# First mixer: where the compression's narrow products stand among the products of the last projected block

**Profiler page.** How to read it: one execution, slowest core, us unless ns; L and a number is a source line. 1 busy time by engine, 2 the same in 40 slices (tenths; PEclk the granted TensorE clock), 3 DMA queues, 4 the chain that set the end, 5 groups by cost and what they waited for, 6 DMA issues and landing times. The chain is left out here.

```text
span 1376.9 us, 19313 instructions
## 1 busy us (share of the span) xinstructions
PE 1320.4 (96%) x7309; PEld 1100.6 (80%) x7309; DVE 811.3 (59%) x1207; ACT 651.1 (47%) x944; POOL 250.6 (18%) x335
## 2 busy tenths in 40 slices
PE   6999999999899999999999999999999988999997
PEld 5997678888799987788887788888867756788886
DVE  4447665555564476654656655557777565655554
ACT  4327754444443466543444644446333653544442
POOL 3520110000000021103000689301453110100000
PEclk9989999999999999999999999999999988999999
DMA  9951456565455644467654655654533233565551
GB/s 339 210 97 32 123 160 203 186 190 192 133 184 184 161 120 107 163 196 181 217 195 131 197 194 183 219 183 136 171 123 123 92 122 124 173 207 184 188 192 45
DMA packets 155419, 225.82 MB, mean 164 GB/s; under 512 B 13027, under 2 KB 107499, under 8 KB 155356
## 3 DMA queue, kind: packets, MB, share of 16 engines
q1 hardware_dynamic: 141296, 208.99, 48.4%
q0 software_dynamic: 9744, 11.55, 4.2%
q10 hardware_dynamic: 4316, 4.43, 1.0%
HBM read 223.59 MB, written 1.27 MB: 163 GB/s over the span
## 5 line engine op out<-in xcount | busy, mean ns | idle before, releaser
L197 PE MATMUL bank<-units_hi,turned_hi 128*128 128x512 f32 (+1 forms) x840 | 326.3, 388 | 5.2 <-DVE turned_lo L365 1.8
L199 PE MATMUL bank<-units_hi,turned_lo 128*128 128x512 f32 (+1 forms) x840 | 320.6, 382 | 0.0
L198 PE MATMUL bank<-units_lo,turned_hi 128*128 128x512 f32 (+1 forms) x840 | 320.5, 382 | 0.0
L526 DVE TENSOR_TENSOR units_lo<-raw_units,units_hi 128x2048 fp32r<-128x2048 f32 x96 | 222.1, 2314 | 154.9 <-ACT units_hi L480 154.9
L180 DVE TENSOR_TENSOR units_lo<-raw_units,units_hi 128x2048 fp32r<-128x2048 f32 (+2 forms) x103 | 232.7, 2265 | 135.7 <-ACT units_hi L172 135.6
L172 ACT ACTIVATE units_hi<-raw_units 128x2048 fp32r<-128x2048 f32 (+2 forms) x103 | 193.1, 1883 | 122.8 <-PE bank L199 111.7
L480 ACT ACTIVATE units_hi<-raw_units 128x2048 fp32r<-128x2048 f32 x96 | 183.5, 1911 | 104.2 <-PE bank L199 95.6
L197 PE MATMUL bank<-units_hi,second_hi 128*128 128x512 f32 (+1 forms) x576 | 226.1, 393 | 6.9 <-ACT rows L2087 2.5
L199 PE MATMUL bank<-units_hi,second_lo 128*128 128x512 f32 (+1 forms) x576 | 223.7, 388 | 0.0
L198 PE MATMUL bank<-units_lo,second_hi 128*128 128x512 f32 (+1 forms) x576 | 223.6, 388 | 0.0
L197 PEld LDWEIGHTS bank<-units_hi,turned_hi 128*128 128x128 f32 x840 | 159.7, 190 | 39.1 <-issue 4.1
(11 more groups left out here) (325 smaller groups left out, 1667.7 us busy)
## 6 DMA issues: line engine op xcount, KB each, us to landing
raw_units<-in_ffn_w_up SPq DMA_DIRECT2D x88, 512.0 KB, 4.7
raw_units<-in_ffn_w_in SPq DMA_DIRECT2D x88, 512.0 KB, 4.6
raw_units<-in_ffn_w_down SPq DMA_DIRECT2D x22, 1024.0 KB, 5.0
raw_units<-in_ffn_w_out SPq DMA_DIRECT2D x22, 1024.0 KB, 5.0
raw_units<-in_w_in SPq DMA_DIRECT2D x18, 1024.0 KB, 5.0
raw_units<-in_b_w_q SPq DMA_DIRECT2D x12, 1024.0 KB, 5.2
raw_units<-in_a_w_in SPq DMA_DIRECT2D x10, 1024.0 KB, 11.8
raw_units<-in_kv_w SPq DMA_DIRECT2D x6, 1024.0 KB, 5.2
```

The source lines that it names most:

```text
L197: pe.matmul(out, lh, rh, start=start, stop=False, skip_group_check=True)
L198: pe.matmul(out, lh, rl, start=False, stop=False, skip_group_check=True)
L199: return pe.matmul(out, ll, rh, start=False, stop=True, skip_group_check=True)
L526: dve.tensor_tensor(m.WL[:, slot(n0 + j), :], m.RAW[:, slot(n0 + j), :], m.WH[:, slot(n0 + j), :].bitcast(F32), ALU.subtract).then_inc(m.l ...
```

**Old kernel.**

| | us |
|---|---|
| median of 3 runs | 1379.42 |
| lowest and highest | 1376.77, 1380.05 |
| profiled execution, its time | 1378.77 |
| profiled execution, its span | 1376.9 |
| TensorE busy (PE) | 1320.4 (96%) |
| VectorE busy (DVE) | 811.3 (59%) |
| ScalarE busy (ACT) | 651.1 (47%) |

**Reference program.**

```python
def nsa_attention(h, w_in, b_gate, pe_k, w1_k, w2_k, pe_v, w1_v, w2_v, w_out, rel_bias):
    proj = h @ w_in                      # q, kc, vc, ks, vs, kwn, vwn, gates
    ...
    k_cmp = compress(kvh(kc), pe_k, w1_k, w2_k)      # gelu(blk @ w1) @ w2
    v_cmp = compress(kvh(vc), pe_v, w1_v, w2_v)
    s = jnp.einsum('bsgrd,bngd->bgrsn', q, k_cmp).astype(jnp.float32) * scale
    p, denom, _ = masked_softmax(s + bias_c, dist_c >= 0)
    p_cmp = p / jnp.maximum(denom, 1e-30)
    o_cmp = jnp.einsum('bgrsn,bngd->bsgrd', p_cmp, v_cmp.astype(jnp.float32))
    ...
    o_win, _ = banded_attention(q, kvh(kwn), kvh(vwn), WIN - 1, 1, rel_bias)
    g = jax.nn.sigmoid((gl + b_gate).astype(jnp.float32)).reshape(B, S, N_KV, GQA_R, 3)
    o = g[..., 0:1] * o_cmp + g[..., 1:2] * o_sel + g[..., 2:3] * o_win
    return o.reshape(B, S, D_MODEL).astype(h.dtype) @ w_out
```

**Change tried.** The products of the last block are cut into parts, one k tile each, and the narrow products are placed between the parts; the compressed scores come in two halves, one for each tile of tokens. On ScalarE the copy of the compressed values (`VCR`) goes from ahead of the compressed softmax's exponential to behind the exponentials of pair 0. The matmuls, their operands and their number stay as they are.

```diff
-def project_keys_a_tensor(pe, m, n, bank, between=None):
+def project_keys_a_tensor(pe, m, n, bank):
     for half in range(2):
-        if half == 1 and between is not None:
-            between()
-        ...
+        for k in range(4):
+            project_keys_a_part(pe, m, n, bank, half, k)
+
+def project_keys_a_part(pe, m, n, bank, half, k):
+    if k == 0:
         pe.wait_ge(m.lo_done, n + half + 1)
+    sl, kt = slot(n + half), 4 * half + k
+    for i in range(2):
+        at = slice(k * 512 + i * P, k * 512 + (i + 1) * P)
+        mm3(pe, m.pb[bank][:, i * S:(i + 1) * S], m.WH[:, sl, at], m.WL[:, sl, at], m.HTH[:, kt, :], m.HTL[:, kt, :],
+            kt == 0 and i == 0)
+    at = slice(k * 512 + S, (k + 1) * 512)
+    for t in range(TT):
+        tok = slice(t * P, (t + 1) * P)
+        ins = mm3(pe, m.pb[bank + 1][:, t * S:(t + 1) * S], m.HTH[:, kt, tok], m.HTL[:, kt, tok], m.WH[:, sl, at],
+                  m.WL[:, sl, at], kt == 0 and t == 0)
+    if k == 3:
         ins.then_inc(m.unit_used, 1)
@@ project_a_tensor
     score_pair_a_tensor(pe, m, 0)
-    compress_scores_tensor(pe, m)
+
+    pe.wait_ge(m.s("gelu1_steps"), 1)
+    project_keys_a_part(pe, m, n + 9, 4, 0, 0)
+    compress_scores_tensor(pe, m, 0)
+    project_keys_a_part(pe, m, n + 9, 4, 0, 1)
+    compress_scores_tensor(pe, m, 1)
+    project_keys_a_part(pe, m, n + 9, 4, 0, 2)
     turn_gate_a_tensor(pe, m)
+    project_keys_a_part(pe, m, n + 9, 4, 0, 3)
     compress_values_tensor(pe, m)
-    pe.wait_ge(m.s("gelu1_steps"), 1)
-    project_keys_a_tensor(pe, m, n + 9, 4, lambda: score_pair_a_tensor(pe, m, 1))
+    project_keys_a_part(pe, m, n + 9, 4, 1, 0)
+    score_pair_a_tensor(pe, m, 1)
+    for k in range(1, 4):
+        project_keys_a_part(pe, m, n + 9, 4, 1, k)
     compress_turn_tensor(pe, m)
@@ project_a_scalar
     compress_weights_scalar(act, m)
     exp_pair_a_scalar(act, m, 0)
+    compress_values_scalar(act, m)
     split_hi(act, m, first_unit("a_out"))
@@ compress_weights_scalar
-    act.wait_ge(m.s("v_cmp_made"), 1)
-    act.activation(m.A.VCR, m.pb[6][:, S:2 * S].rearrange("p (g d) -> p g d", g=KV), ACT.Copy)\
-        .then_inc(m.s("v_cmp_ready"), 1)
     act.wait_ge(m.s("cmp_shifted"), 1)
     sc = m.A.SC.rearrange("p t h n -> p (t h) n")[:, :, 0:NCMP]
     act.activation(sc, sc, ACT.Exp).then_inc(m.s("cmp_exp"), 1)
+
+def compress_values_scalar(act, m):
+    act.wait_ge(m.s("v_cmp_made"), 1)
+    act.activation(m.A.VCR, ...).then_inc(m.s("v_cmp_ready"), 1)
```

More of the change, by code:

```diff
@@ L1011, in compress_keys_tensor, with compress_scores_tensor @@
     ins.then_inc(m.s("k_cmp_made"), 1)
-def compress_scores_tensor(pe, m):
+def compress_scores_tensor(pe, m, t):
     pe.wait_ge(m.s("k_cmp_ready"), 1)
[L1017 to L1022, removed]
+    for T in range(8):
+        G, r = T // 4, T % 4
+        out = m.pb[2 + t][:, 0:256].rearrange("p (g r n) -> p g r n", g=4, r=4)[:, 2 * G:2 * G + 2, r, :]
+        ins = mm(pe, out, m.A.QT[:, G, r, t * P:(t + 1) * P], m.A.KCB[:, G, :, :], T == 0)
+    ins.then_inc(m.s("cmp_scored"), 1)
 def compress_values_tensor(pe, m):
@@ L1081, in compress_weights_scalar @@
 def compress_weights_scalar(act, m):
+    act.wait_ge(m.s("cmp_shifted"), 1)
+    sc = m.A.SC.rearrange("p t h n -> p (t h) n")[:, :, 0:NCMP]
+    act.activation(sc, sc, ACT.Exp).then_inc(m.s("cmp_exp"), 1)
+def compress_values_scalar(act, m):
     act.wait_ge(m.s("v_cmp_made"), 1)
@@ L1084, in compress_weights_scalar @@
         .then_inc(m.s("v_cmp_ready"), 1)
-    act.wait_ge(m.s("cmp_shifted"), 1)
-    sc = m.A.SC.rearrange("p t h n -> p (t h) n")[:, :, 0:NCMP]
-    act.activation(sc, sc, ACT.Exp).then_inc(m.s("cmp_exp"), 1)
 def compress_turned_scalar(act, m):
```

**Forecast.** The prediction took TensorE to bound the stage; of about 4.6 us gained there, 3.0 us reach the attention and pass to the end: 1379.4 - 3.0 = 1376.4 us, range 1373.6 to 1379.6.

**Outcome.** The edit hardly moved the run time (-0.2%).

| | before | after |
|---|---|---|
| median, us | 1377.32 (10 runs) | 1374.53 (10 runs) |
| lowest and highest | 1376.23, 1380.05 | 1373.61, 1376.68 |
| profiled span | 1376.9 | 1373.0 |

The ratio is 0.998 with a 95% interval of 0.9972 to 0.9989: a gain of 2.8 us, between 1.5 and 3.9. It is small and clear of noise.

A forecast was written before the change was run, and what follows sets the result against it.

The forecast's parts named there:

- The clock stays up: Last block on TensorE: 12 wide matmuls between the narrow groups keep the clock at full speed, 0.12 us an instruction.
- The strongest way to a slower kernel: Clock falls about 5 us into the mixture; attention starts some 3 us later, 1382.5 us; slower was given 0.07.
- The prediction's picture of the fall: Before, TensorE makes narrow products only from 86.54 us; by 96 to 98 us its granted clock is 0.50.
- TensorE gains 4.6 us: On TensorE, the last block's second half with pair 1 ends near 106.5 us against 111.1, about 4.6 us gained.
- Not all of it reaches the attention: Scores and gates end later, so VectorE's chain lets the attention start near 109.2 us instead of 112.14: 3.0 us gained.
- The sum: Whole kernel: the 3.0 us gained at the attention's start pass on to the end, 1379.4 - 3.0 = 1376.4 us.

**Why the prediction was right.**

**The main cause.** The gain of 2.8 us (ratio 0.998, interval 0.9972 to 0.9989) comes from TensorE's clock. Before, the engine made only narrow float32 products (32 to 64 columns) from about 88 us, and its granted clock was 0.81 at 90 to 92 us and then 0.50, the 1.2 GHz level, until the wide matmuls of the last block (256 columns, on rounded parts) had run for 5.3 us. With wide matmuls among the narrow ones it stayed at 1.00. In the old order with one k tile (12 wide matmuls) made at two more places, a pure addition of some 2.9 us of work, the clock stayed at 1.00, the stage from the gate projection to the attention was 2.01 us shorter, and the kernel faster (ratio 0.9989, interval 0.998 to 0.9998). With narrow products repeated instead the clock fell as before and the stage was 1.60 us longer.

**The clock stays up.** The prediction expected that wide matmuls between the narrow groups would keep the clock at full speed. All hung on this step, and no row of before showed it. It held: 1.00 in every stretch from 86 to 112 us. The strongest way to a slower kernel, that the clock falls in the mixture all the same, did not occur. It was a real way, though. With a single repeated k tile in the old order the clock did fall, near 94 us, and with the narrow products in one piece behind the first half of the last block it fell near 98. The prediction's picture of the fall was also too coarse in one place: it had narrow products only from 86.54 us, but that row also holds pair 0 with up to 256 columns, and 12 us of products of 60 columns just ahead of the gates had left the clock at 1.00.

**TensorE gains 4.6 us.** The prediction had the second half of the last block done near 106.5 us against 111.1, and it was done at 106.5. The starts in the two profiles divide the gain. The compressed keys, pair 0 and the compressed scores went from 5.28 to 4.75 us (0.5), the turned gates from 0.44 to 0.25 (0.2), the compressed values from 3.44 to 1.70 (1.7), and the last block with pair 1 from 14.94 to 13.06 (1.9): 4.3 us are the clock, less what the cuts cost. The first 24 wide matmuls at the low clock alone took 5.26 us, 2.4 more than at 0.12 us each; 0.5 of that is lost again, at least in part because the second wide matmul behind a narrow group starts after 0.20 to 0.22 us where 0.12 is usual. The wait of 0.50 us ahead of the values, which VectorE's spread of the hidden values ended, is the order's part. From the first gate product to the last transposes that makes 4.8 us. The prediction left this wait out of its words; its timeline had filled it.

**Not all of it reaches the attention.** The prediction let VectorE's list set the start of the attention and followed it: compressed bias from 96.8 us (measured 96.66), low part of the output unit from 103.8 (103.71), copy of bank 5 done at 109.3 (109.05), attention from 109.2 (109.15). TensorE idles for 1.62 us ahead of it, forecast 1.7. That this chain sets the start was tested: with the two gate transposes moved ahead of the compressed scores and nothing else, VectorE's bias started 1.61 us earlier than in the kernel after and the attention 1.60 us earlier, and the kernel took 1372.71 us, ratio 0.9967 (0.9955 to 0.9979) to before.

**The sum.** 3.0 us were forecast at the start of the attention and 2.99 appeared there in the profiles; the first matmul of the mixer's output projection was 3.00 us earlier as well. The whole kernel gained 2.8. The forecast of 1376.4 us stands 1.9 us above the measured 1374.53, because it was reckoned from a median of three runs (1379.42), and that of ten is 1377.32. The size of the change was right; the base was the part off. That 2.8 came so near 3.0 is in part luck. The prediction passed the 3.0 us on to the end unchanged, but in the profiles the lead moves between 3.0 and 5.6 us behind the first mixer, with stretches at a low clock that are longer in one kernel or the other, and is 3.9 at the end (1376.9 - 1373.0). Of that, 1.3 us were gained near 1020 us (granted clock 0.83 from 1010 to 1030 us before, 0.91 after) and 1.6 lost near 1155 us (1.00 from 1150 to 1160 us before, 0.83 after).

**What stays open.** In two of the experiments the whole time did not follow the stage: narrow products repeated cost 3.9 us (2.6 to 5.1) where the stage grew by 1.6, and the narrow products in one piece gained 0.1 us (1.5 gained to 1.1 lost) where the stage shrank by 1.8. The profiles show stretches at a low clock elsewhere whose length differs: from 370 to 390 us the granted clock is 0.83 before and 0.74 in both of these, and each falls back there by 0.7 us against the kernel before. What makes them longer or shorter no run tested, and with one profile for each kernel it is not known how often the clock falls where in the other executions. How many wide matmuls the mixture needs was not measured beyond the cases above. Nor was it tested which property holds the clock: the wide matmuls differ from the narrow ones both in columns (256 against 32 to 64) and in number type (rounded parts against plain float32).

**What to carry to other kernels.**

A stretch of small products, here of 32 to 64 columns, can cost twice: for itself, and again in the large matmuls behind it, which start at the low clock. Where large products without a dependency are at hand, placing them among the small ones gives that back, and the granted clock by stretch, not the busy share, shows whether it did. Then look at who is fed by the delayed small products: here two gate transposes, which could start at 89.45 us and stood at 96.12, held the attention back by 1.4 us of the stage, where the change gained 2.8.

**What the runs showed of the hardware.**

- TensorE lost its clock while busy in 2.00 of 2.00 us: with the first half of the compressed scores made twice it was busy from 86 to 112 us without a gap, and the granted clock was 0.74 from 90 to 92 us and then 0.50 all the same. But 12 us of float32 products of 60 columns in the same kernels, from 72 to 84 us, left it at 1.00. The Trainium skill ("TensorE: Matmul & The Clock Gate", "HAM oscillation — how this bites in real kernels") tells of a clock that falls because TensorE waits for loads; in this case no such wait was needed.
- Adding work made a kernel faster: with 24 wide matmuls repeated, 2.9 us at 0.12 us each, the stage was 2.01 us shorter and the ratio of the whole time 0.9989.
- Float32 products of 32 columns, 0.12 us an instruction at the full clock (16 in 1.87 us), cost as much as a wide matmul of 256 columns on rounded parts, 0.12 us from start to start. At the low clock the compressed values, products of 64 columns, took 0.23 us an instruction (16 in 3.67 us) and the wide matmuls 0.22.
- A fall of the clock does not have the same length in every build: near 1020 us the fall was longer in the kernel before than in the six others (0.83 against 0.91 from 1010 to 1030 us), worth 1.3 us against the kernel after.
